# Routing of token tile 0 set inside the output projection's last block, tile 1's behind it

## The chip, the cores and the metric

The kernel runs on one core of one Trainium2 chip. The metric is the device time of one execution in microseconds (us), from runs of the whole program; lower is better.

## What is computed

A two-layer encoder over 256 tokens with 1024 features. Each layer is attention, an output projection added to the residual rows `h`, and then a hierarchical mixture of experts: 4 groups of 8 experts, of which each token takes one group and two experts in it. The choice has to be known before the experts start, since their inputs are gathered by it. Cut to this:

```python
def hierarchical_moe(x, w_group, b_group, w_router, b_router, w_gate, w_up, w_down):
    group_logits = (xt @ w_group) + b_group
    g_top_p, g_idx = lax.top_k(jax.nn.softmax(group_logits, axis=-1), 1)
    group_onehot = one_hot(g_idx[:, 0], N_GROUPS)
    expert_logits = einsum('td,dge->tge', xt, w_router) + b_router
    sel_logits = einsum('tge,tg->te', expert_logits, group_onehot)
    e_top_p, e_idx = lax.top_k(softmax(sel_logits, axis=-1), TOP_K_IN_GROUP)
    ...
    for g in range(N_GROUPS):
        h = silu(einsum('td,edf->tef', xt, w_gate[g])) * einsum('td,edf->tef', xt, w_up[g])
        y = y + einsum('tef,efd->td', h * combine[:, g, :, None], w_down[g])

for layer in range(DEPTH):
    h = h + attention(...) @ w_o
    h = h + hierarchical_moe(rms_norm(h, ffn_norm[layer]), ...)
return rms_norm(h, final_norm)
```

## The kernel before

The 256 tokens lie in two tiles of 128 (`t` = 0 and 1). The weights stream from HBM through a ring of 12 slots of 2 MB each, by DMAs that SyncE (SP) issues when a slot has been freed; GpSimd (POOL) counts the frees, in an order written out by hand, and also works out each tile's 1/rms (`norm`). All the orders on the engines are written out by hand, with semaphores between the engines; the number of loops is small, the expert part being a loop of eight laps, each of four experts.

The stage around the change stands between attention and the experts, once in each layer:

- PE, `project_out(layer, i)`: block `i` is tile `i // 2`, half `i % 2` of the 1024 columns: eight matmuls of 128 x 512, accumulated in one PSUM bank. Blocks 0 and 1 are tile 0, 2 and 3 tile 1.
- VectorE (DVE), `add_attention(layer, i)` (L1043): adds a finished block to `h`.
- PE, `transpose_rows` (L1318): 8 transposes of a tile's rows, tile 0 and then tile 1; ScalarE (ACT, L809) copies the first four of a tile from PSUM to `xT`, DVE (L971) the other four.
- PE, the router's logits (L1462): eight matmuls for a tile, each two instructions, in two halves of the array's columns; DVE copies the result (L1056); PE adds the two halves (L1477, the fold), which needs `half_done` of both tiles.
- DVE, `route`: the logits scaled and biased (L1062), the largest group (L1067), its index (L1072), the other groups masked (L1074, L1078), the largest experts (L1085), their indices (L1090): each step is issued for both tiles in turn, and then waited for once (`link`). Then the one-hot rows (L1093), `member` (L1096), and, after PE has counted the tokens ahead (L1490), the places (L1108) and the first gather's rows (L1135, L1144).
- PE, `start_sums` (L1472): `h` into the accumulator banks, 12 matmuls between the fold and the counting, 4 behind it. They are in PE's queue ahead of the counting matmuls:

```python
                start_sums(0, 0, 4)
                start_sums(1, 0, 2)

                pe.wait_ge(member_done, layer + 1)
```

The stage ends with the first gather (L1515). The tiles' 1/rms comes from ACT's square of the rows (L800) and POOL (L716, L719). Work buffers of the choice (`logit`, `gtop8`, ...) lie in `oT`, which also holds the attention output that the projection reads.

Of the kernel before, what the change touches and what calls it, by code (L numbers as in the profile page):

```python
# [24 lines left out]
ALU = mybir.AluOpType  # L25
# [3 lines left out]
P = 128  # L29
# [206 lines left out]
def build(nc, x, first_in_, small_in, w_a, w_moe0, w_b, w_moe1, final_norm, out):  # L236
    w_moe = (w_moe0, w_moe1)
    ctx = ExitStack()
    with ctx:
# [95 lines left out]
        tiny = cutter(flat_o[:, D:2 * D], D)  # L335
# [3 lines left out]
        gne = tiny(T * NG).rearrange("p (t n) -> p t n", t=T)  # L339
        gexp = tiny(T * NG).rearrange("p (t n) -> p t n", t=T)  # L340
        gsum = tiny(T)
        oh = tiny(2 * T * EXP).rearrange("p (r t n) -> p r t n", r=2, t=T)
# [359 lines left out]
        def _(pool):  # L702
# [8 lines left out]
            def norm(n):  # L711

                for t in range(T):
# [41 lines left out]
            norm(1)  # L755
# [23 lines left out]
            norm(3)  # L779
# [166 lines left out]
        def _(dve):  # L946
# [16 lines left out]
            def store_transposed(n, gains, done=xt_dve):  # L963

                for t in range(T):
                    dve.wait_ge(xt_psum, T * (n - 1) + t + 1)
                    for gi, dst in gains:
                        src = ps[:, xt_bank(n, t) + 1, :].rearrange("p (k q) -> p k q", k=4)
                        d = dst[:, 4:8, P * t:P * (t + 1)]
                        if gi is None:  # L970
                            last = V.tensor_copy(d, src)  # L971
                        else:
                            last = V.tensor_tensor(d, src, bc(gain[:, gi, 4:8].unsqueeze(2), 2, P), ALU.mult)
                    last.then_inc(done, 1)
# [71 lines left out]
            for i in range(4):  # L1046
                add_attention(0, i)

# [3 lines left out]

            def route(layer):
                for t in range(T):
                    dve.wait_ge(half_psum, T * layer + t + 1)
                    V.tensor_copy(lgT[:, t, :], ps[:, B_LOGIT[t], 0:P]).then_inc(half_done, 1)  # L1056
                dve.wait_ge(lg_psum, layer + 1)
                lg = ps[:, 4, 0:T * 64].rearrange("p (t n) -> p t n", t=T)[:, :, 0:NLOG]

                dve.wait_ge(rstd_done, T * (2 + 2 * layer))  # L1060
                for t in range(T):
                    last = V.scalar_tensor_tensor(out=logit[:, t, :], in0=lg[:, t, :],  # L1062
                                                  scalar=ss[:, 2, t:t + 1], in1=rbias[:, layer, :],
                                                  op0=ALU.mult, op1=ALU.add)
                link(last)
                for t in range(T):
                    last = V.max(gtop8[:, t, :], logit[:, t, 0:NPAD])  # L1067
                link(last)
                V.tensor_tensor(gexp[:, :, :], logit[:, :, 0:NG], spread(gtop8[:, :, 0:1], NG), ALU.subtract
                                ).then_inc(gsub_done, 1)  # L1070
                for t in range(T):
                    last = V.max_index(idx8[:, 0, t, :], gtop8[:, t, :], logit[:, t, 0:NPAD])  # L1072
                link(last)
                link(V.tensor_tensor(gne[:, :, :], bc(iota[:, 0:NG].unsqueeze(1), 1, T),  # L1074
                                     spread(idx8[:, 0, :, 0:1], NG), ALU.not_equal))

                for t in range(T):
                    last = V.scalar_tensor_tensor(out=among[:, t, :].rearrange("p (g e) -> p g e", g=NG),  # L1078
                                                  in0=bc(gne[:, t, :].unsqueeze(2), 2, NE),
                                                  scalar=OTHER_GROUP,  # L1080
                                                  in1=logit[:, t, NPAD:].rearrange("p (g e) -> p g e", g=NG),
                                                  op0=ALU.mult, op1=ALU.add)
                link(last)
                for t in range(T):
                    last = V.max(etop8[:, t, :], among[:, t, :])  # L1085
                link(last)
                V.tensor_tensor(e2.unsqueeze(2), etop8[:, :, 1:2], etop8[:, :, 0:1], ALU.subtract
                                ).then_inc(gsub_done, 1)
                for t in range(T):
                    last = V.max_index(idx8[:, 1, t, :], etop8[:, t, :], among[:, t, :])  # L1090
                link(last)
# [34 lines left out]
            def moe(layer, before):  # L1126
                store_transposed(1 + 2 * layer, [(None, xT)])
# [160 lines left out]
            for i in range(1, 4):  # L1288
                add_attention(1, i)
            moe(1, its)  # L1290
# [14 lines left out]
        def _(pe):  # L1305
# [7 lines left out]
            def transpose_rows(n):  # L1313

                for t in range(T):
                    rows_stand(pe, n, t)
                    for k in range(KD):
                        last = nc.tensor.transpose(ps[:, xt_bank(n, t) + k // 4, P * (k % 4):P * (k % 4 + 1)],  # L1318
                                                   h[:, t, P * k:P * (k + 1)], ident)
                    last.then_inc(xt_psum, 1)  # L1320
# [129 lines left out]
            for i, m0 in enumerate((6, 6, 6, 0)):  # L1450
# [314 lines left out]
```

## Time and profile before

| | |
|---|---|
| time, median of 3 runs | 1083.62 us (1083.56 to 1085.22) |
| the profiled execution's own time | 1084.96 us |
| its span, first to last instruction | 1082.1 us |
| PE, DVE, ACT, POOL busy | 79%, 15%, 20%, 2% of the span |
| DMA's main queue | 94.1% of 16 engines' span |
| mean granted TensorE clock | 0.909 |

Busy shares are averages over a span with different limits in its stages. A busy PE is one with a matmul in its pipeline, whose ends are modelled. The clock is the share of full speed that was granted. The chain of work that ended last names, for each moment, what the end of the execution hung on.

### The profile page before, as it was taken

The page shows a single profiled execution, that of the slowest core. Times are in us where ns is not written, and L with a number is a line of the kernel's source. Part 1 is how long each engine was busy: PE and PEld are TensorE (multiplying, and loading weights), DVE is VectorE, ACT ScalarE, POOL GpSimd, SP SyncE. Part 2 cuts the span into 40 slices and gives each one's busy share as a digit, 9 for nine tenths or more (in the row PEclk, how much of TensorE's full clock was granted, in tenths as well). Part 3 has the DMA queues.
Part 4 walks back from the last instruction along what each step waited for, and adds up shares of the span by engine and source line. Part 5 has one row for each costly group of instructions (what it writes and reads, how often), then busy time and mean ns, then how long its engine had stood idle before and what let it go on. Part 6 is the DMA issues. An engine that isn't in the chain of part 4 may idle for free.

```text
span 1082.1 us, 23111 instructions
## 1 busy us (share of the span) xinstructions
PE 855.5 (79%) x10032; PEld 518.9 (48%) x10032; DVE 162.9 (15%) x510; ACT 212.4 (20%) x489; POOL 16.3 (2%) x39
## 2 busy tenths in 40 slices
PE   9999999965867766666879999996584857766686
PEld 4787465633534443434545546653252534433343
DVE  1334230100000000000113613110010000100001
ACT  1122131220211112020212513212020201111021
POOL 0000000000000000000001000000000000000000
PEclk9999999988888888887999999998797988888898
DMA  9981679999999999999999967999999999999997
GB/s 382 427 385 65 253 293 433 441 438 429 431 429 434 446 429 431 431 434 420 432 423 428 430 245 298 427 437 443 434 431 426 436 441 434 431 429 436 420 427 296
DMA packets 19465, 433.85 MB, mean 401 GB/s; under 512 B 2160, under 2 KB 2416, under 8 KB 6000
## 3 DMA queue, kind: packets, MB, share of 16 engines
q1 hardware_dynamic: 19440, 433.51, 94.1%
q8 instruction: 17, 0.28, 0.1%
q14 instruction: 8, 0.07, 0.0%
HBM read 432.45 MB, written 1.05 MB: 401 GB/s over the span
## 4 chain that ended last, share of the span: by engine, by line
DMA 63%; PE 33%; DVE 2%; issue 1%; ACT 0%; SPq 0%; DVEq 0%; ACTq 0%; POOLq 0%
DMA ring<-in_w_moe 63%; PE ps L1386 5%; PE ps L1370 5%; PE ps L1532 5%; PE ps L1596 3%; PE ps L1338 3%; PE ps L1620 3%; PE ps L1515 2%; PE ps L1502 1%; PE ps L1311 1%; PE ps L1562 1%; PE ps L1692 1%; PE ps L1435 1%; PE ps L1423 1%; PE ps L1318 1%
## 5 line engine op out<-in xcount | busy, mean ns | idle before, releaser
L1532 PE MATMUL ps<-ring,xT 128*32 128x256 f32 x4096 | 268.6, 407 | 99.5 <-SPq L579 61.6
L1532 PEld LDWEIGHTS ps<-ring,xT 128*32 128x32 f32 x4096 | 128.8, 116 | 207.1 <-SPq L579 66.4
L1596 PE MATMUL ps<-ring,hT 128*32 128x256 f32 x2048 | 141.2, 421 | 103.9 <-SPq L579 85.7
L1596 PEld LDWEIGHTS ps<-ring,hT 128*32 128x32 f32 x2048 | 66.6, 119 | 170.4 <-issue 114.4
L1173 DVE TENSOR_TENSOR sil<-sil,ps 128x128 f32<-128x128 f32 x64 | 18.4, 288 | 570.2 <-ACT sil L875 570.2
L1515 PE MATMUL ps<-oT,h 128*128 128x128 f32 x512 | 79.5, 294 | 1.1 <-DVE oT L1144 0.7
L1502 PE MATMUL ps<-oT 32*128 32x256 f32 x1024 | 73.3, 400 | 8.1 <-ACT oT L878 8.1
L878 ACT ACTIVATE oT<-ps 128x256 f32<-128x256 f32 x64 | 24.5, 383 | 278.5 <-PE ps L1596 278.5
L1515 PEld LDWEIGHTS ps<-oT,h 128*128 128x128 f32 x512 | 64.1, 193 | 27.0 <-issue 19.4
L875 ACT ACTIVATE sil<-ps 128x128 f32<-128x128 f32 x64 | 17.7, 277 | 287.4 <-PE ps L1532 287.4
L866 ACT ACTIVATE xT<-ps,par 128x128 f32<-128x128 f32 x128 | 47.0, 367 | 102.4 <-PE ps L1515 98.6
L1502 PEld LDWEIGHTS ps<-oT 32*128 32x128 f32 x1024 | 46.3, 184 | 37.8 <-issue 20.7
L1370 PE MATMUL ps<-ring,oT 128*128 128x512 f32 x128 | 56.9, 597 | 0.4 <-DVE oT L1247 0.4
L1386 PE MATMUL ps<-xT,ring 128*128 128x256 f32 x256 | 56.9, 381 | 0.0
L1386 PEld LDWEIGHTS ps<-xT,ring 128*128 128x128 f32 x256 | 48.2, 190 | 7.7 <-issue 1.5
L1311 PE MATMUL ps<-par 128*128 128x256 f32 x192 | 50.0, 397 | 0.0
L1135 DVE TENSOR_TENSOR oT<-par,rank 128x128 f32<-128x128 f32 x68 | 16.1, 277 | 177.1 <-PE ps L1515 177.1
L1311 PEld LDWEIGHTS ps<-par 128*128 128x128 f32 x192 | 33.9, 189 | 13.0 <-issue 9.8
L1370 PEld LDWEIGHTS ps<-ring,oT 128*128 128x128 f32 x128 | 23.7, 190 | 28.5 <-issue 28.5
L1562 PEld LDWEIGHTS ps<-par,oT 128*32 128x32 f32 x1024 | 33.1, 120 | 7.7 <-issue 4.0
L1562 PE MATMUL ps<-par,oT 128*32 128x128 f32 x1024 | 36.7, 286 | 0.0
L1338 PE MATMUL ps<-ring,oT 128*128 128x512 f32 x64 | 29.0, 612 | 0.2 <-DVE oT L983 0.2
(142 smaller groups left out, 460.2 us busy)
## 6 DMA issues: line engine op xcount, KB each, us to landing
ring<-in_w_moe SPq DMA_DIRECT2D x16, 4096.0 KB, 19.1
ring<-in_w_moe SPq DMA_DIRECT2D x26, 2048.0 KB, 24.8
ring<-in_w_moe SPq DMA_DIRECT2D x20, 1024.0 KB, 18.7
ring<-in_w_a SPq DMA_DIRECT2D x7, 2048.0 KB, 20.2
ring<-in_w_b SPq DMA_DIRECT2D x4, 2048.0 KB, 35.2
ring<-in_w_moe SPq DMA_DIRECT2D x14, 512.0 KB, 28.3
ring<-in_first SPq DMA_DIRECT2D x1, 1536.0 KB, 9.1
h<-in_x SPq DMA_DIRECT2D x2, 512.0 KB, 14.6
```

Source lines behind the costliest of these rows:

```text
L866: nc.scalar.activation(xg[:, k, :], ps[:, B_XG[k % 2], 0:QUAD * CAP], ACT.Copy, scale=gain[:, gi, k:k + 1]).then_inc(xg_done, 1)
L878: nc.scalar.activation(yq, ps[:, B_Y, 0:D // 4], ACT.Copy).then_inc(y_act, 1)
L1311: MM(ps[:, bank, 2 * P:4 * P], ident, par[:, 0:2 * P], start=True, stop=True)
L1338: return MM(ps[:, 4 + 2 * half + t, :], xTa[:, k, P * t:P * (t + 1)], wv, start=k == 0, stop=k == KD - 1)
L1370: last = MM(ps[:, WO_BANKS[layer][i], :], oT[:, m, P * t:P * (t + 1)], w[:, m, :], start=m == 0, stop=m == KD - 1)
L1386: last = MM(ps[:, j, 0:SEQ], w[:, k, c0:c0 + P], xT[:, k, :], start=k == 0, stop=k == KD - 1)
L1502: last = MM(acc[:, t, c, :], selT[r, e % 2, t, :], yq[r, :], start=False, stop=False, skip_group_check=True)
L1515: last = MM(ps[:, B_XG[k % 2], 0:QUAD * CAP], h[:, t, P * k:P * (k + 1)], selg[:, t, :], start=t == 0, stop=t == T - 1)
L1532: last = MM(ps[CAP * j:CAP * (j + 1), B_GU, 0:2 * P].rearrange("p (u f) -> p u f", u=2), xg[:, kk, CAP * e:CAP * (e + 1)], w[:, k, :, P * ...
L1562: last = MM(ps[CAP * c:CAP * (c + 1), B_SEL, at:at + P], selg[:, t, CAP * (e0 + x):CAP * (e0 + x + 1)], ident, start=True, stop=True, skip ...
L1596: last = MM(ps[CAP * c:CAP * (c + 1), B_Y, 0:256], hT[:, b, CAP * j:CAP * (j + 1)], w[:, j, 256 * c:256 * (c + 1)], start=j == 0, stop=j = ...
L1620: last = MM(ps[:, 6 + i % 2, :], xT[:, k, P * t:P * (t + 1)], w[:, k, :], start=k == 0, stop=k == KD - 1)
```

## The change

Within the last block of the projection (block 3, tile 1's second half) PE now runs tile 0's routing work: the 8 transposes ahead of the block, its logits after two of the block's eight matmuls, and its fold after four. DVE makes tile 0's choice (`choose(layer, 0)`) between the additions of blocks 2 and 3. Tile 1's transposes, logits, fold and choice follow the block alone; the steps that take both tiles (the two subtractions for the exponentials, the one-hot rows and what comes after) stand behind them. Tile 1's first four transposes wait only for block 2's addition. POOL works out tile 0's 1/rms before it waits for block 3. The work buffers move to columns of `oT` that only tile 0's blocks read. Cut to its core:

```diff
--- before.py
+++ after.py
-        tiny = cutter(flat_o[:, D:2 * D], D)
+        tiny = cutter(oT[:, KD // 2, 0:P], P)
...
-            def norm(n):
-
-                for t in range(T):
+            def norm(n, tiles=range(T)):
+
+                for t in tiles:
...
             for i in range(2):
                 free(wo_psum, 3 + i)
-            norm(1)
+                norm(1, (i,))
...
             for i in range(2):
                 free(wo_psum, 4 + 3 + i)
-            norm(3)
+                norm(3, (i,))
...
+            def choose(layer, t):
+
+                n = 1 + 2 * layer
+                dve.wait_ge(xt_psum, T * (n - 1) + t + 1)
+                V.tensor_copy(xT[:, 4:8, P * t:P * (t + 1)],
+                              ps[:, xt_bank(n, t) + 1, :].rearrange("p (k q) -> p k q", k=4)).then_inc(xt_dve, 1)
+                dve.wait_ge(half_psum, T * layer + t + 1)
+                V.tensor_copy(lgT[:, t, :], ps[:, B_LOGIT[t], 0:P]).then_inc(half_done, 1)
+                dve.wait_ge(rstd_done, T * n + t + 1)
+                dve.wait_ge(lg_psum, T * layer + t + 1)
+                link(V.scalar_tensor_tensor(out=logit[:, t, :], in0=ps[:, 4, 64 * t:64 * t + NLOG],
+                                            scalar=ss[:, 2, t:t + 1], in1=rbias[:, layer, :],
+                                            op0=ALU.mult, op1=ALU.add))
+                link(V.max(gtop8[:, t, :], logit[:, t, 0:NPAD]))
+                if t == T - 1:
+                    V.tensor_tensor(gexp[:, :, :], logit[:, :, 0:NG], spread(gtop8[:, :, 0:1], NG), ALU.subtract
+                                    ).then_inc(gsub_done, 1)
+                link(V.max_index(idx8[:, 0, t, :], gtop8[:, t, :], logit[:, t, 0:NPAD]))
+                link(V.tensor_tensor(gne[:, t, :], iota[:, 0:NG], bc(idx8[:, 0, t, 0:1], 1, NG), ALU.not_equal))
+                link(V.scalar_tensor_tensor(out=among[:, t, :].rearrange("p (g e) -> p g e", g=NG),
...
+                link(V.max(etop8[:, t, :], among[:, t, :]))
...
+                link(V.max_index(idx8[:, 1, t, :], etop8[:, t, :], among[:, t, :]))
...
-            for i in range(4):
+            for i in range(3):
                 add_attention(0, i)
+            choose(0, 0)
+            add_attention(0, 3)
 
             def route(layer):
...
+                choose(layer, 1)
...
-            for i in range(1, 4):
+            for i in range(1, 3):
                 add_attention(1, i)
+            choose(1, 0)
+            add_attention(1, 3)
             moe(1, its)
...
+            def transpose_rows(n, t):
+
+                for k in range(KD):
+                    if k % 4 == 0:
+                        if n == 2:
+                            pe.wait_ge(added[t], 2)
+                        else:
+                            pe.wait_ge(h_done, 4 * (n // 2) + 2 * t + k // 4 + 1)
+                    last = nc.tensor.transpose(ps[:, xt_bank(n, t) + k // 4, P * (k % 4):P * (k % 4 + 1)],
+                                               h[:, t, P * k:P * (k + 1)], ident)
+                last.then_inc(xt_psum, 1)
+
+            def logits(layer, t):
+
+                xt_stands(1 + 2 * layer, t)
...
+                last.then_inc(half_psum, 1)
+
+            def add_halves(layer, t):
+
+                pe.wait_ge(half_done, T * layer + t + 1)
+                MM(ps[:, 4, 64 * t:64 * t + NLOG], lgT[:, t, :], fold, start=True, stop=True,
+                   skip_group_check=True).then_inc(lg_psum, 1)
...
-            for i, m0 in enumerate((6, 6, 6, 0)):
-                project_out(0, i, None, m0)
+            for i in range(3):
+                project_out(0, i, None, 6)
+
+            def finish_projection(layer, its=None):
+
+                transpose_rows(1 + 2 * layer, 0)
+                project_out(layer, 3, its, 0, 2)
+                logits(layer, 0)
+                project_out(layer, 3, its, 2, 4)
+                add_halves(layer, 0)
+                project_out(layer, 3, its, 4)
+
+            pe.wait_ge(prepared, 1)
+            finish_projection(0)
 
             def moe(layer, before):
-                transpose_rows(1 + 2 * layer)
-                pe.wait_ge(prepared, 1)
-                for t in range(T):
-                    xt_stands(1 + 2 * layer, t)
...
+                transpose_rows(1 + 2 * layer, 1)
+                logits(layer, 1)
...
-                pe.wait_ge(half_done, T * (layer + 1))
-                for t in range(T):
-                    last = MM(ps[:, 4, 64 * t:64 * t + NLOG], lgT[:, t, :], fold, start=True, stop=True,
-                              skip_group_check=True)
-                last.then_inc(lg_psum, 1)
+                add_halves(layer, 1)
...
-            pe.wait_ge(h_done, 4 + 1)
-            project_out(1, 3, its)
+            finish_projection(1, its)
             moe(1, its)
```

PE, layer 0, from the third block's last matmuls to the first fold, as issued before (L1370 is the projection, L1318 the transposes, L1462 the logits, L1477 the folds):

```order
L1370 MATMUL ps<-ring,oT 128x512 x5
L1370 MATMUL ps<-ring,oT 128x512 [waits landed7]
L1370 MATMUL ps<-ring,oT 128x512 x7
L1318 MATMUL ps<-par,h 128x128 [waits h_done]
L1318 MATMUL ps<-par,h 128x128 x7
L1318 MATMUL ps<-par,h 128x128 [waits h_done]
L1318 MATMUL ps<-par,h 128x128 x7
L1462 MATMUL ps<-xT,par 64x128 [waits xt_dve,xt_act,prepared]
L1462 MATMUL ps<-xT,par 64x128 x7
L1462 MATMUL ps<-xT,par 64x128 [waits xt_dve,xt_act]
L1462 MATMUL ps<-xT,par 64x128 x7
L1477 MATMUL ps<-par,oT 128x40 [waits half_done]
```

The same place of the changed kernel (L1384 is the projection, L1315 the transposes, L1325 the logits, L1333 the fold):

```order
L1315 MATMUL ps<-par,h 128x128 [waits h_done,prepared]
L1315 MATMUL ps<-par,h 128x128 x3
L1315 MATMUL ps<-par,h 128x128 [waits h_done]
L1315 MATMUL ps<-par,h 128x128 x3
L1384 MATMUL ps<-ring,oT 128x512 [waits landed7]
L1384 MATMUL ps<-ring,oT 128x512
L1325 MATMUL ps<-xT,par 64x128 [waits xt_dve,xt_act]
L1325 MATMUL ps<-xT,par 64x128 x7
L1384 MATMUL ps<-ring,oT 128x512 x2
L1333 MATMUL ps<-par,oT 128x40 [waits half_done]
L1384 MATMUL ps<-ring,oT 128x512 x4
L1315 MATMUL ps<-par,h 128x128 [waits h_done]
```

Half of the work that stood behind the block's eight matmuls now stands ahead of them and among them. The last row is the first of tile 1's transposes; behind it come three more, four with a wait of their own on the last addition, the logits and the fold.

DVE, layer 0, from the additions to the first index search, before (L1043 is the addition, L971 the copy of the transposes, L1056 that of the logits):

```order
L1043 TENSOR_TENSOR h<-h,ps 128x512 [waits wo_psum] x4
L971 COPY xT<-ps 128x4x128 [waits xt_psum] x2
L1056 COPY oT<-ps 128x128 [waits half_psum] x2
L1062 SCALAR_TENSOR_TENSOR oT<-ps,ss,par 128x40 [waits rstd_done,lg_psum]
L1062 SCALAR_TENSOR_TENSOR oT<-ps,ss,par 128x40
L1067 MAX oT<-oT 128x8 [waits vchain]
L1067 MAX oT<-oT 128x8
```

And in the changed kernel (L1041 is the addition, L1052 and L1055 the two copies, L1058 the scaled logits, L1061 to L1076 the steps of the choice), from behind the third addition to tile 1's two copies:

```order
L1052 COPY xT<-ps 128x4x128 [waits xt_psum]
L1055 COPY oT<-ps 128x128 [waits half_psum]
L1058 SCALAR_TENSOR_TENSOR oT<-ps,ss,par 128x40 [waits lg_psum,rstd_done]
L1061 MAX oT<-oT 128x8 [waits vchain]
L1065 MAX_INDEX idx<-oT 128x8 [waits vchain]
L1066 TENSOR_TENSOR oT<-par,idx 128x4 [waits vchain]
L1067 SCALAR_TENSOR_TENSOR oT<-oT 128x32 [waits vchain]
L1072 MAX oT<-oT 128x8 [waits vchain]
L1076 MAX_INDEX idx<-oT 128x8 [waits vchain]
L1041 TENSOR_TENSOR h<-h,ps 128x512 [waits wo_psum,vchain]
L1052 COPY xT<-ps 128x4x128 [waits xt_psum]
L1055 COPY oT<-ps 128x128 [waits half_psum]
```

The fourth addition now stands behind the whole of tile 0's choice, and each step of the choice serves one tile.

## Rows read from the trace of the kernel before

**Rows 1.** Page, the chain that ended last: shares of the span by engine

```profile
DMA 63%; PE 33%; DVE 2%; issue 1%; ACT 0%; SPq 0%; DVEq 0%; ACTq 0%; POOLq 0%
```

**Rows 2.** The chain in order of time: start us, us, what

```profile
147.95 1.16 PE ps L1515 x8
...
200.09 33.57 DMA ring<-in_w_moe
...
657.13 1.16 PE ps L1515 x8
...
709.40 33.08 DMA ring<-in_w_moe
```

**Rows 3.** Timeline, layer 0's stage: start us, us, engine, line [idle before]

```profile
129.79 8.32 PE L1370 MATMUL ps<-ring,oT 128*128 128x512 f32 x19
...
137.95 2.04 PE L1318 MATMUL ps<-par,h 128*128 128x128 f32 x16
...
138.15 0.69 DVE L1043 TENSOR_TENSOR h<-h,ps 128x512 f32<-128x512 f32 x1 [6.18 <-PE ps L1370]
138.19 0.33 SPq L677 DMA_DIRECT2D ring<-in_w_moe  x1
...
139.02 0.69 DVE L971 COPY xT<-ps 128x512 f32<-128x512 f32 x1 [0.18 <-PE ps L1318]
...
139.92 2.04 PE L1462 MATMUL ps<-xT,par 128*64 128x128 f32 x32
...
141.99 0.29 DVE L1056 COPY oT<-ps 128x128 f32<-128x128 f32 x1 [0.64 <-PE ps L1462]
142.01 0.55 POOL L719 TENSOR_TENSOR ss<-ss,expo 128x1 f32<-128x1 f32 x1
...
142.34 0.64 PE L1477 MATMUL ps<-par,oT 128*128 128x40 f32 x4 [0.38 <-DVE oT L1056]
...
142.80 2.92 PE L1472 MATMUL ps<-h,par 128*128 128x128 f32 x24
```

**Rows 4.** The chain, 142.9 to 148 us: DVE's steps for both tiles, then the counting

```profile
143.01 0.44 DVE oT L1062 x2
...
143.47 0.25 DVE oT L1067 x2
...
143.91 0.30 DVE idx L1072 x3
...
144.44 0.31 DVE oT L1078 x2
...
144.77 0.30 DVE oT L1085 x2
...
145.25 0.34 DVE idx L1090 x3
...
146.30 0.30 PE ps L1490 x5
```

**Rows 5.** Groups by shape, 143 to 149 us, DVE: busy us, mean ns of one

```profile
L1062 DVE SCALAR_TENSOR_TENSOR oT<-ps,ss,par 128x40 f32<-128x40 f32 x2 | 0.4, 254 | 0.7 <-PE ps L1477 0.7
...
L1072 DVE FIND_INDEX8 idx<-oT 128x8 uint32<-128x8 f32 x2 | 0.3, 160 | 0.0
L1078 DVE SCALAR_TENSOR_TENSOR oT<-oT 128x32 f32<-128x32 f32 x2 | 0.3, 191 | 0.0
L1085 DVE MAX8 oT<-oT 128x8 f32<-128x32 f32 x2 | 0.3, 188 | 0.0
```

**Rows 6.** Windows: stretch, us, PE, PEld, DVE, ACT, POOL busy, granted clock, DMA share, GB/s

```profile
225.00:226.00 1.00, 0.20 (x2) 0.01 (x1) 0.00 (x0) 0.37 (x1) 0.00 (x0) 1.00 0.76 328
229.00:230.00 1.00, 0.00 (x0) 0.00 (x0) 0.00 (x0) 0.00 (x0) 0.00 (x0) 0.50 0.61 262
239.00:240.00 1.00, 1.00 (x8) 0.92 (x8) 0.00 (x0) 0.30 (x1) 0.00 (x0) 0.95 0.61 262
149.00:150.00 1.00, 0.99 (x9) 0.68 (x12) 0.17 (x1) 0.56 (x3) 0.00 (x0) 1.00 0.00 0
```

More of the change, by code:

```diff
@@ L969, in store_transposed @@
                         d = dst[:, 4:8, P * t:P * (t + 1)]
[L970 to L973, printed above, removed]
+                        last = V.tensor_tensor(d, src, bc(gain[:, gi, 4:8].unsqueeze(2), 2, P), ALU.mult)
                     last.then_inc(done, 1)
@@ L1044, in add_attention @@
                                 ).then_inc(h_done, 1)
-            for i in range(4):
-                add_attention(0, i)
             def spread(x3, n):
                 return bc(x3, 2, n)
-            def route(layer):
-                for t in range(T):
[L1055 to L1060, printed above, removed]
-                for t in range(T):
[L1062 to L1091, printed above, removed]
@@ L1126, in moe @@
             def moe(layer, before):
-                store_transposed(1 + 2 * layer, [(None, xT)])
                 route(layer)
@@ L1311, in warm @@
                     MM(ps[:, bank, 2 * P:4 * P], ident, par[:, 0:2 * P], start=True, stop=True)
[L1313 to L1320, printed above, removed]
+            def transpose_rows(n, t):
[10 more added lines that the diff above has]
+                xt_stands(1 + 2 * layer, t)
+                for i in range(KD // 2):
+                    for u in range(2):
+                        k0 = A_ROUTER + (KD * layer + 2 * i + u) * NLOG
+                        last = MM(ps[DH * u:DH * (u + 1), B_LOGIT[t], 0:P], par[:, k0:k0 + DH],
+                                  xT[:, 2 * i + u, P * t:P * (t + 1)], start=i == 0,
+                                  stop=i == KD // 2 - 1, skip_group_check=True)
+                last.then_inc(half_psum, 1)
[3 more added lines that the diff above has]
+                   skip_group_check=True).then_inc(lg_psum, 1)
             def xt_stands(n, t):
@@ L1449, in _ @@
             pe.wait_ge(o_done, PAIRS)
-            for i, m0 in enumerate((6, 6, 6, 0)):
-                project_out(0, i, None, m0)
-            def moe(layer, before):
-                transpose_rows(1 + 2 * layer)
-                pe.wait_ge(prepared, 1)
-                for t in range(T):
-                    xt_stands(1 + 2 * layer, t)
-                    for i in range(KD // 2):
-                        for u in range(2):
-                            k0 = A_ROUTER + (KD * layer + 2 * i + u) * NLOG
-                            last = MM(ps[DH * u:DH * (u + 1), B_LOGIT[t], 0:P], par[:, k0:k0 + DH],
-                                      xT[:, 2 * i + u, P * t:P * (t + 1)], start=i == 0,
-                                      stop=i == KD // 2 - 1, skip_group_check=True)
-                    last.then_inc(half_psum, 1)
+            for i in range(3):
[9 more added lines that the diff above has]
+            finish_projection(0)
+            def moe(layer, before):
+                transpose_rows(1 + 2 * layer, 1)
+                logits(layer, 1)
                 def start_sums(t, c0, c1):
@@ L1606, in _ @@
             its = pe.snap(n1 * NQ)
-            transpose_rows(2)
+            for t in range(T):
+                transpose_rows(2, t)
             def project_q(i, k0=0, k1=KD):
```

12 lines of the change are left out of this document (10 added, 2 removed).

## The prediction

> **What bounds the kernel now.** I read the shares of the chain first: 63% DMA, 33% PE, 2% DVE [rows 1]. The chain in order of time says where: from the first gather at 147.95 the work is PE's until 200.09, then the expert weights' DMAs, and the same again from 657.13 and 709.40 [rows 2]. So a microsecond lost or won in either layer's routing moves that layer's first laps, the DMAs that they release, and the end. Is there slack in the DMAs? In the microsecond ahead of the restart their share is 0.00 [rows 6]: the ring is full and waits for PE's first frees. A delay of the gather is thus passed on whole, once in each layer.
>
> Then I read the stage itself. Layer 0's last projection matmuls end where the transposes start, at 137.95, and the first gather starts at 147.95: 10.0 us. What the reader is to see in [rows 3] is that PE has almost no hole in the first 4 us: the projection runs unbroken, 16 transposes follow (2.04 us), then 32 logit instructions (2.04 us) from 139.92. The addition of block 3 (138.15, 0.69 us) and the copies of `xT` (139.02, 0.69 us) pass while PE works on the other tile. The first real waits are for the logits' copy (0.38 us before the fold at 142.34), and for DVE's chain of small steps after 143.01, which ends in the counting at 146.30 [rows 4].
>
> **The change, part by part.** All times in us; layer 0, and layer 1 has the same orders.
>
> *What moves into the block.* Half of the transposes, 2.04 / 2 = 1.02; half of the logits, 2.04 / 2 = 1.02; half of the fold. From the fold's start at 142.34 to the sums' end at 142.80 + 2.92 = 145.72 there are 4 + 24 instructions in 3.38, so 0.12 each, and two are 0.24 [rows 3]. PE is busy through the block, so I add all: 2.28. The block ends at 137.95 + 2.28 = 140.23. Do the moved parts wait there? A projection matmul is two of the 0.43 instructions (19 in 8.32, rounded by the window's ends), two matmuls are 1.7. Behind the transposes a copy takes 0.69 and behind the logits 0.29 with some 0.1 of hand-over, so both are covered. Block 1's addition is covered by block 2's last two matmuls.
>
> *What is left behind the block, counted from its end.* Addition of block 3 done at 0.20 + 0.69 = 0.89 (138.15 against 137.95); hand-over 0.05 as from the copies' end to the next engine in the same rows (0.94). Tile 1's first four transposes run meanwhile, the other four then take 0.51 (1.45). Copies: 0.05 + 0.69 (2.19); hand-over 0.05, logits 1.02 (3.26); their copy ends 0.32 later, as 142.28 against 139.92 + 2.04 (3.58); fold 0.06 later (3.64), so at 143.87. DVE's scaled logits came 0.67 behind the fold's start before, with two instructions more; 0.43 now. That makes 144.30, against 143.01: **1.29 later**. In short, tile 0's PE work had covered tile 1's addition and copies for nothing; now it is paid in the block, and PE stands idle for both.
>
> *What DVE's chain gains.* Each step served two tiles, the second following while the first drained. One tile's step costs one instruction's duration, so splitting does not halve it. Pair against single [rows 4, 5]: 0.44 - 0.254 = 0.19; 0.30 - 0.160 = 0.14 (first search); 0.31 - 0.191 = 0.12; 0.30 - 0.188 = 0.11; for the first largest and the second search I take their twins' 0.10 and 0.15. Sum 0.81. `member` would thus be 1.29 - 0.81 = 0.48 late.
>
> *What PE's queue does to that.* The counting matmuls stand behind 12 matmuls of `start_sums` (24 instructions). Before, these ended at 145.72 and PE waited for `member` until 146.30. Now the fold starts at 143.87, and 2 + 24 instructions of 0.12 end at 147.0: the counting is 0.7 late, and the wait for `member` is gone, replaced by one for the sums. From there to the gather nothing changes.
>
> So +0.7 in each layer. The bounds: if the sums did not hold the counting, +0.48; if inserting costs nothing in the block at all, 0.7 - 2.28 = -1.6; at the upper end, +0.5 more for three re-entries into the projection and the extra waits, estimated from the 0.38 to 0.4 us that one missed hand-over shows [rows 3], so +1.2.
>
> *1/rms of tile 1.* POOL finished at 142.56, that is 2.52 after the start of tile 1's copies (139.02 + 1.02 = 140.04) [rows 3]. Now it ends at 1.50 + 2.52 = 4.02 behind the block, the logits are wanted at 4.07: a tie where 0.45 was free. Each 0.1 over costs 0.1.
>
> *DMAs.* The free of a slot that let the transfers of 138.19 go follows block 3, so it is 2.28 late, and the load ahead for lap 1, which waits for tile 1's logits, some 1.5 late. Both are hidden by the idle DMAs ahead of the restart. If that cover were gone they would queue up directly with lap 0's traffic and cost up to what overlaps, under 1. I take 0.
>
> Sum: 2 x 0.7 = +1.4. The profiled execution took 1084.96, which is 1.3 above the median, so it would read 1086.4; for the median, 1083.62 + 1.4 = **1085.0**. A measurement can tell about 0.2%, 2.2 us, from no change, so this counts as none.
>
> **A rule weighed.** PE in this stage waits 0.38 for the logits' copy [rows 3] and 0.58 for `member` (145.72 to 146.30). If the wish is to shorten such holes, the pieces of DVE's work should be smaller; here they are already single small instructions, and the second tile's cost 0.1 to 0.2 each. The Trainium skill (Perfetto Trace Analysis, Optimizing Scalar/DVE Operations) says that where these engines aren't saturated but cause bubbles on others, breaking their instructions up may let work finish sooner. By it the change gains 0.81 a layer on DVE; by the rows PE gives back 1.29.
>
> **Rivals.**
>
> *Free insertion (faster).* If transposes and logits slid under the long 512-column matmuls, the block would not grow. For it: they are small. Against: the 19 projection instructions fill their 8.32 without a hole, and 16 transposes fill 2.04 when alone [rows 3]. It decides for faster by over 0.2% once more than 1.8 of the 2.28 vanish in each layer; fully free it gives 1083.6 - 3.2 = 1080.4. Chance 8%.
>
> *Nothing lost, nothing won.* The hand-overs are shorter than I take them, and DVE's singles shorter: +0.1 a layer, 1083.8. Chance 13%.
>
> *DVE late for block 3's addition (slower).* The whole choice of tile 0 stands ahead of it on DVE, and behind it wait PE's second four transposes, ACT's square and POOL. Tile 0's fold starts 1.02 + 1.7 + 1.02 + 1.7 = 5.5 into 9.2, DVE's steps start 0.43 later and need about 1.8 (2.6 for both, less 0.8), so they are done some 1.5 before the block ends. If they or a hand-over ran 1.5 to 2.5 over, or 1/rms became the bound, 0.5 to 1.5 a layer more: 1086.5 to 1088, say 1087. Chance 10%.
>
> *The clock (slower).* Through this stage the granted clock is full, 2.4 GHz. It falls to 0.50, 1.2 GHz, by 229, after PE stopped in the microsecond from 225, and is back only in the microsecond from 239 [rows 6]. If tile 1's exposed waits brought such a fall at PE's work, with half of those 10 us spent working, 5 us at half speed would lose 2.5 in each layer: 1085.0 + 5.0 = 1090.0 (an estimate). Against: the new holes are 0.4 and 0.8 long, with work between, and PE stood idle longer in that stretch from 225. Chance 4%.
>
> **How the numbers follow.** My forecast, +0.4 to +1.2 a layer, has the other 65%. The range takes in little change below and the upper bound (2.4) with the runs' own spread (1.7 us) above: 1083.0 to 1087.2; it leaves out free insertion, most of the clock case and part of the late addition. Faster by over 0.2%: 8%. Slower by over 0.2%: 4% for the clock, 8% of the late addition's 10, 11% of the forecast's upper end: 23%. Within: 69%.
>
> **What the profile after would show.** Right: the time from block 2's end to block 3's end grows from 6.9 to about 9.2 in both layers, projection instructions still 0.43; behind the block PE waits twice that it did not before, some 0.4 for the last addition and 0.8 for the copies; the step on tile 1's scaled logits about 4.1 behind the block's end; no wait for `member` ahead of the counting, which follows `start_sums` directly; the gather about 0.7 later than 147.95 and 1.4 later than 657.13. DMA's pause before the restart stays. Wrong: a block that grows by less than 2; a wait of the last addition on DVE's own chain; POOL's 1/rms as the releaser of tile 1's scaled logits; a clock under 1.00 between 140 and 200.

## The result: 0.25% slower

The changed kernel took 1086.76 us in the median of 14 runs (1085.12 to 1088.14), the kernel before 1084.09 in 14 runs beside it (1083.55 to 1085.22). The ratio is 1.0025, with a 95% interval of 1.0018 to 1.0032, so +2.7 us, between 2.0 and 3.5. It lies inside the stated range, but nearer to its upper end, and twice as far from no change as the 1.4 us that were forecast: the interval's lower end, 2.0, is above 1.4.

The profiled execution took 1086.57 us, its span is 1084.7. The chain that ended last divides as before:

```profile
DMA 64%; PE 32%; DVE 2%; issue 1%; SPq 1%; ACT 0%; DVEq 0%; POOLq 0%; ACTq 0%
```

The chain in order of time (start us, us, what) answers to [rows 2]. The profile starts 0.33 us early against that of before, at the projection's additions already, so what counts are distances in it:

```profile
148.68 1.16 PE ps L1527 x8
...
200.82 34.36 DMA ring<-in_w_moe
...
659.66 1.16 PE ps L1527 x8
...
711.94 33.21 DMA ring<-in_w_moe
```

The timeline of layer 0's stage, which answers to [rows 3] (L1041 is the addition, L1315 the transposes, L1325 the logits, L1333 a fold, L1058 the scaled logits, L1488 `start_sums`, L1502 the counting, L1384 the projection):

```profile
130.75 1.04 PE L1315 MATMUL ps<-par,h 128*128 128x128 f32 x8
...
130.95 0.69 DVE L1041 TENSOR_TENSOR h<-h,ps 128x512 f32<-128x512 f32 x1 [1.03 <-PE ps L1384]
...
131.63 1.88 PE L1384 MATMUL ps<-ring,oT 128*128 128x512 f32 x4
...
133.44 1.09 PE L1325 MATMUL ps<-xT,par 128*64 128x128 f32 x16
...
134.46 1.98 PE L1384 MATMUL ps<-ring,oT 128*128 128x512 f32 x4
...
136.28 0.31 PE L1333 MATMUL ps<-par,oT 128*128 128x40 f32 x2
...
136.42 3.68 PE L1384 MATMUL ps<-ring,oT 128*128 128x512 f32 x8
...
138.20 0.18 DVE L1076 FIND_INDEX8 idx<-oT 128x8 uint32<-128x32 f32 x1
...
139.94 0.60 PE L1315 MATMUL ps<-par,h 128*128 128x128 f32 x4
...
140.21 0.69 DVE L1041 TENSOR_TENSOR h<-h,ps 128x512 f32<-128x512 f32 x1 [1.82 <-PE ps L1384]
...
140.95 0.66 PE L1315 MATMUL ps<-par,h 128*128 128x128 f32 x4 [0.41 <-DVE h L1041]
...
141.65 0.69 DVE L1052 COPY xT<-ps 128x512 f32<-128x512 f32 x1 [0.75 <-PE ps L1315]
...
142.49 1.09 PE L1325 MATMUL ps<-xT,par 128*64 128x128 f32 x16 [0.88 <-DVE xT L1052]
...
143.62 0.29 DVE L1055 COPY oT<-ps 128x128 f32<-128x128 f32 x1 [1.28 <-PE ps L1325]
143.64 0.55 POOL L720 TENSOR_TENSOR ss<-ss,expo 128x1 f32<-128x1 f32 x1
...
143.96 0.41 PE L1333 MATMUL ps<-par,oT 128*128 128x40 f32 x2 [0.38 <-DVE oT L1055]
...
144.21 2.92 PE L1488 MATMUL ps<-h,par 128*128 128x128 f32 x24
144.50 0.26 DVE L1058 SCALAR_TENSOR_TENSOR oT<-ps,ss,par 128x40 f32<-128x40 f32 x1 [0.59 <-PE ps L1333]
...
146.75 0.22 DVE L1089 TENSOR_TENSOR member<-oT 128x64 bf16<-128x64 f32 x1
...
147.03 0.29 PE L1502 MATMUL ps<-member,counting 128*128 128x32 bf16 x5
```

What the reader is to see: within the block PE never waits, and tile 0's choice is done (138.20 + 0.18 = 138.38) 1.8 us ahead of the last addition. Behind the block there are two waits of PE that were not there before, 0.41 for the addition and 0.88 for the copies.

I measure the stage from the start of block 2's addition to the first gather. Before, it is 147.95 - 131.28 = 16.67 us in layer 0 and 16.66 in layer 1; after, 148.68 - 130.95 = 17.73 and 659.66 - 641.93 = 17.73. **So +1.06 us in layer 0 and +1.07 in layer 1**, where 0.7 was forecast. It splits in three: block 3 (addition to addition) 9.26 instead of 6.87, +2.39; from there to tile 1's scaled logits 4.29 instead of 4.86, -0.57; from there to `member` 2.25 instead of 3.01, -0.76. From `member` to the gather it is 1.93 in both.

### The profile page after: what moved, and what is told of

Same layout as the page of the kernel before. It is cut to its first block, busy times and chain, and to the rows that moved or that the text cites. A ratio compares the mean times of both kernels' runs of the same rounds, so it can differ in the third digit from the quotient of the medians.

```text
span 1084.7 us, 23117 instructions
## 1 busy us (share of the span) xinstructions
PE 866.7 (80%) x10032; PEld 522.2 (48%) x10032; DVE 164.2 (15%) x512; ACT 212.6 (20%) x489; POOL 16.3 (2%) x39
## 3 DMA queue, kind: packets, MB, share of 16 engines
HBM read 432.45 MB, written 1.05 MB: 400 GB/s over the span
## 4 chain that ended last, share of the span: by engine, by line
DMA 64%; PE 32%; DVE 2%; issue 1%; SPq 1%; ACT 0%; DVEq 0%; POOLq 0%; ACTq 0%
DMA ring<-in_w_moe 63%; PE ps L1384 5%; PE ps L1400 5%; PE ps L1544 4%; PE ps L1608 3%; PE ps L1633 3%; PE ps L1352 2%; PE ps L1527 2%; PE ps L1514 1%; PE ps L1305 1%; DMA ring<-in_first 1%; PE ps L1574 1%; PE ps L1705 1%; PE ps L1449 1%; PE ps L1437 1%
## 5 line engine op out<-in xcount | busy, mean ns | idle before, releaser
L1544 PE MATMUL ps<-ring,xT 128*32 128x256 f32 x4096 | 274.5, 414 | 95.6 <-SPq L580 55.8
L1514 PE MATMUL ps<-oT 32*128 32x256 f32 x1024 | 77.7, 420 | 8.1 <-ACT oT L879 8.1
L1527 PE MATMUL ps<-oT,h 128*128 128x128 f32 x512 | 81.7, 299 | 1.1 <-DVE oT L1136 0.7
L1514 PEld LDWEIGHTS ps<-oT 32*128 32x128 f32 x1024 | 48.7, 194 | 41.2 <-issue 23.4
L1384 PE MATMUL ps<-ring,oT 128*128 128x512 f32 x128 | 58.2, 600 | 0.4 <-DVE oT L1239 0.4
L1384 PEld LDWEIGHTS ps<-ring,oT 128*128 128x128 f32 x128 | 23.2, 190 | 26.0 <-issue 26.0
```

Source lines behind the costliest of these rows:

```text
L1384: last = MM(ps[:, WO_BANKS[layer][i], :], oT[:, m, P * t:P * (t + 1)], w[:, m, :], start=m == 0, stop=m == KD - 1)
L1514: last = MM(acc[:, t, c, :], selT[r, e % 2, t, :], yq[r, :], start=False, stop=False, skip_group_check=True)
L1527: last = MM(ps[:, B_XG[k % 2], 0:QUAD * CAP], h[:, t, P * k:P * (k + 1)], selg[:, t, :], start=t == 0, stop=t == T - 1)
L1544: last = MM(ps[CAP * j:CAP * (j + 1), B_GU, 0:2 * P].rearrange("p (u f) -> p u f", u=2), xg[:, kk, CAP * e:CAP * (e + 1)], w[:, k, :, P * ...
```

## The experiments

Each was built from the kernel before or the changed one by the edit shown. Ratios are to the kernel before, run beside it on the same chip, whose median was 1084.1 to 1084.2 each time. "Stage" is the distance defined above, and "first wait" is the distance from layer 0's gather to the end of the first long wait for DMAs (before: 200.09 + 33.57 - 147.95 = 85.71 us).

| kernel | median us | ratio, 95% interval | stage, layer 0, 1 | first wait |
|---|---|---|---|---|
| before (as in the rows) | 1084.09 | 1 | 16.67, 16.66 | 85.71 |
| changed | 1086.76 | 1.0025 (1.0018, 1.0032) | 17.73, 17.73 | 86.50 |
| layer0_only | 1086.00 | 1.0014 (1.0006, 1.0023) | 17.74, 16.72 | 86.29 |
| layer1_only | 1085.18 | 1.0010 (1.0001, 1.0019) | 16.72, 17.72 | 85.43 |
| after_again | 1086.46 | 1.0022 (1.0013, 1.0031) | 17.73, 17.72 | 85.50 |
| pair_choice | 1087.45 | 1.0031 (1.0018, 1.0043) | 18.40, 18.40 | 86.20 |
| transposes_only | 1085.32 | 1.0012 (1.0003, 1.0021) | 17.10, 17.09 | 85.30 |
| transposes_twice | 1088.01 | 1.0037 (1.0023, 1.0050) | 18.61, 18.61 | 86.02 |
| sums_behind | 1095.52 | 1.0104 (1.0089, 1.0120) | 21.2, 22.0 | 85.7 |
| split_folds | 1083.63 | 0.9995 (0.9986, 1.0004) | 16.32, 16.33 | 86.11 |
| late_free | 1084.11 | 0.9998 (0.9989, 1.0007) | 16.67, 16.65 | 85.75 |
| before_again, before_third | 1084.02, 1084.68 (one run each) | | 16.67, 16.65; 16.65, 16.66 | 85.20, 85.90 |
| after_third | 1086.36 (one run) | | 17.73, 17.71 | 85.98 |

### Does each layer cost the same, and is the delay passed on?

layer0_only and layer1_only keep the change in one layer and give the other the order of before. The core of the edit, for layer 0 alone:

```diff
             def finish_projection(layer, its=None):
+                if layer == 1:
+                    if layer:
+                        pe.wait_ge(h_done, 4 + 1)
+                    project_out(layer, 3, its)
+                    return
...
-                transpose_rows(1 + 2 * layer, 1)
-                logits(layer, 1)
+                first = 1 if layer == 0 else 0
+                for t in range(first, T):
+                    if first == 0:
+                        pe.wait_ge(h_done, 4 * layer + 2 * (t + 1))
+                    transpose_rows(1 + 2 * layer, t)
+                for t in range(first, T):
+                    logits(layer, t)
```

> The change in layer 0 alone; layer 1 in the order of before. Theory A (the stage's price, passed on whole): the stage of layer 0 from block 2's end to the first gather grows by 1.06 us as in the profile after, layer 1's by nothing; the time is 1.1 us above before, ratio 1.0010. Theory B (the DMAs' stretch after layer 0's second lap, which took 34.36 us against 33.57 in the profiles, is part of the change): 1.1 + 0.8 = 1.9 us above before, ratio 1.0018, and the first long wait for DMAs is again 34.3 or more.

> The change in layer 1 alone. Theory A: 1.1 us above before, ratio 1.0010, layer 1's first gather late by 1.1 against its block 2, layer 0 as before. Theory B: the same 1.1 here, since the stretch stands behind layer 0; the two layers' kernels then don't cost the same.

The stage is +1.07 in layer 0 and +0.06 in layer 1 for the first kernel, the other way round for the second. The ratios, +1.5 us (0.6 to 2.5) and +1.1 us (0.1 to 2.1), both hold the 1.1 of theory A. They add up to 2.6, as the whole change has it. The first also fits theory B's 1.9, and its first wait is long (34.16 us for its row of DMAs, where theory B wanted 34.3); more on that below.

transposes_twice issues tile 0's transposes a second time, ahead of block 3 (the second writes the same values):

```diff
-                transpose_rows(1 + 2 * layer, 0)
+                transpose_rows(1 + 2 * layer, 0, 2)
                 project_out(layer, 3, its, 0, 2)
```

> The changed kernel with tile 0's eight transposes issued twice ahead of block 3 (the second writes the same values). Theory (what is put into the block costs its PE time, and the gather's delay is passed on whole): the block is 1.02 longer in each layer, 2.0 us above the changed kernel, 4.2 above before, ratio 1.0039. Rival (the ring's DMAs absorb part of a delay): less than 1 us above the changed kernel.

Its timeline of PE:

```profile
130.65 1.91 PE L1315 MATMUL ps<-par,h 128*128 128x128 f32 x16
...
132.40 1.88 PE L1384 MATMUL ps<-ring,oT 128*128 128x512 f32 x4
```

The second eight take 0.87 us (the projection starts 1.75 behind the transposes, against 131.63 - 130.75 = 0.88), the stage grows by 0.88 in both layers, and the ratio goes from 1.0025 and 1.0022 to 1.0037. What is put into the block costs its PE time in full, with nothing of it swallowed by the long matmuls beside it; that it reaches the end is the likelier reading, since the medians moved by 1.3 to 1.6 us for 1.76, but the intervals alone wouldn't show it.

### What is exposed when only the transposes move

transposes_only starts from the kernel before: tile 0's transposes go ahead of block 3 and their copy ahead of the last addition; logits, folds and the choice in pairs stay behind.

```diff
             for i, m0 in enumerate((6, 6, 6, 0)):
+                if i == 3:
+                    transpose_rows(1, (0,))
                 project_out(0, i, None, m0)
...
-                transpose_rows(1 + 2 * layer)
+                transpose_rows(1 + 2 * layer, (1,))
```

> Only tile 0's transposes move ahead of block 3; logits, folds and the choice stand behind it, for both tiles, as before. Theory (PE time in the block counts in full, a hole is filled by what is left): block 1.03 longer; behind it the addition is exposed (0.4 of wait), the copies are covered by tile 0's logits; the scaled logits come 4.7 us behind the block's end against 5.06 before; +0.67 in each layer, 1.3 us above before, ratio 1.0012. Rival (inserted work is part free, or the holes' fills cost nothing): below +0.3 in each layer, 1.0005 or less.

```profile
131.60 0.69 DVE L1043 TENSOR_TENSOR h<-h,ps 128x512 f32<-128x512 f32 x1 [1.03 <-PE ps L1383]
...
139.34 0.69 DVE L1043 TENSOR_TENSOR h<-h,ps 128x512 f32<-128x512 f32 x1 [6.18 <-PE ps L1383]
...
140.09 0.66 PE L1331 MATMUL ps<-par,h 128*128 128x128 f32 x4 [0.34 <-DVE h L1043]
...
140.68 2.04 PE L1477 MATMUL ps<-xT,par 128*64 128x128 f32 x32
```

The addition's wait appears (0.34), the copies' doesn't, since tile 0's logits start at once behind the transposes. The stage is +0.43 in both layers, not +0.67: the block grew by 0.87 (139.34 - 131.60 = 7.74, against 6.87) and not by 1.03 (a unit of 8 transposes costs 0.87 in a row of matmuls that never stops; of [rows 3] I had taken half of 2.04, which holds a last drain), and the tail from the last addition to the gather shrank by 0.44. The time, +1.3 us by the ratio (0.3 to 2.3), fits either.

### What DVE's early choice gives

pair_choice keeps PE and POOL as changed, but DVE makes only tile 0's two copies early and then all the steps for both tiles in pairs:

```diff
-                dve.wait_ge(rstd_done, T * n + t + 1)
-                dve.wait_ge(lg_psum, T * layer + t + 1)
...
                 if t == T - 1:
...
+                    choose_both(layer)
+            def choose_both(layer):
+                n = 1 + 2 * layer
+                dve.wait_ge(rstd_done, T * (n + 1))
+                dve.wait_ge(lg_psum, T * (layer + 1))
+                for t in range(T):
+                    last = V.scalar_tensor_tensor(out=logit[:, t, :], in0=ps[:, 4, 64 * t:64 * t + NLOG],
+                                                  scalar=ss[:, 2, t:t + 1], in1=rbias[:, layer, :],
+                                                  op0=ALU.mult, op1=ALU.add)
+                link(last)
```

> PE and POOL as in the changed kernel; DVE copies tile 0's transposes and logits early, but makes the choice for both tiles in pairs behind block 3, as before. Theory (DVE's gain is one instruction's duration for each step): the time from the scaled logits to member is 3.0 us again, not 2.25, so the gather is 0.76 later than in the changed kernel, in each layer: 1.5 us above it, 3.6 above before, ratio 1.0034. Rival (the early choice gains nothing since the sums hold the counting matmuls anyway): as the changed kernel, 1.0020.

Its chain, and then the groups of the changed kernel in the same stretch (mean ns of one), beside which [rows 4] and [rows 5] stand:

```profile
144.35 0.44 DVE oT L1065 x2
...
147.34 0.24 DVE member L1106
```

```profile
L1058 DVE SCALAR_TENSOR_TENSOR oT<-ps,ss,par 128x40 f32<-128x40 f32 x1 | 0.3, 258 | 0.6 <-PE ps L1333 0.6
...
L1072 DVE MAX8 oT<-oT 128x8 f32<-128x32 f32 x1 | 0.2, 194 | 0.0
...
L1061 DVE MAX8 oT<-oT 128x8 f32<-128x8 f32 x1 | 0.2, 170 | 0.0
```

From the scaled logits to `member` are 2.99 us again, and the stage is 0.67 longer than in the changed kernel (a little was won ahead of it: with no step of the choice ahead of it on DVE, the last addition starts 140.07 - 139.87 = 0.20 behind the block's end, not 140.21 - 139.94 = 0.27). So by the profile DVE's early choice is a gain of some 0.7 us a layer, and the rule weighed in the prediction holds for DVE by itself; the price is paid on PE. The time went the same way but doesn't show it by itself: 1.0031 against 1.0025 and 1.0022 is 0.7 and 1.0 us, for 1.3 in the two stages, and the intervals overlap.

### What start_sums does in the stage

sums_behind moves all of `start_sums` behind the counting matmuls:

```diff
                 add_halves(layer, 1)
-                start_sums(0, 0, 4)
-                start_sums(1, 0, 2)
...
                 last.then_inc(rank_psum, 1)
-                start_sums(1, 2, 4)
+                start_sums(0, 0, 4)
+                start_sums(1, 0, 4)
```

> The changed kernel with all of start_sums behind the counting matmuls. Theory of the prediction (PE's queue holds the counting by 0.2 us): the counting starts up to 0.2 earlier after member, but 12 more matmuls (1.46 us of PE) now stand between the counting and the first gather, where 1.1 of hole is left after 4: they must all be done before the gather at 1.65 behind the counting, and 4.1 us of them are not, so the gather is about 2.6 later in each layer: 5 us above the changed kernel. It tells whether start_sums is work that the choice hides (then this), or work with slack elsewhere (then no change).

```profile
147.12 0.32 PE ps L1499 x5
147.44 4.93 PE ps L1488 x32
152.37 0.89 PE ps L1525 x8
```

The windows of the same stretch (stretch, us, PE, PEld, DVE, ACT, POOL busy, granted clock, DMA share, GB/s):

```profile
145.00:146.00 1.00, 0.00 (x0) 0.00 (x0) 0.86 (x7) 0.21 (x1) 0.00 (x0) 1.00 1.07 438
146.00:147.00 1.00, 0.00 (x0) 0.00 (x0) 0.90 (x8) 0.46 (x2) 0.00 (x0) 0.78 0.97 397
147.00:148.00 1.00, 0.88 (x8) 0.88 (x9) 0.85 (x7) 1.00 (x1) 0.00 (x0) 0.50 1.05 430
...
149.00:150.00 1.00, 1.00 (x7) 1.00 (x7) 0.78 (x8) 0.00 (x0) 0.18 (x1) 0.52 0.00 0
150.00:151.00 1.00, 1.00 (x11) 1.00 (x11) 0.08 (x1) 0.00 (x0) 0.00 (x0) 1.00 0.00 0
```

Two things follow. First, `member` stands as far behind block 2's addition as in the changed kernel (15.81 against 15.80), and so does the counting behind `member` (0.28 in both, and 0.28 in the kernel before). The sums therefore did not hold the counting in the changed kernel, and that term of my sum is gone. It is near a tie, though: in its timeline above they end (144.21 + 2.92 = 147.13, a modelled end) just as `member` is ready, and the chain that ended last runs through them there and not through DVE's steps:

```profile
144.38 2.75 PE ps L1488 x24
```

Only the run without the sums shows that they cost nothing. Second, the price was larger than expected, 3.5 and 4.3 us a layer instead of 2.6, and by the ratios the kernel is some 8.6 us above the changed one, where 5 was expected. (The arithmetic in my expectation is muddled; what it comes to is that sums without cover delay the gather.) The clock is the reason for the difference: PE had nothing to do for 2.66 us behind the fold, the granted clock fell from full, 2.4 GHz, to half, 1.2 GHz, and came back only in the microsecond from 150. 32 sums took 4.93 us, where at full clock, by 24 in 2.92, they take 3.9. In layer 1 it fell earlier, in the microsecond from 658, and lasted into that from 665, though the hole was the same 2.66 us:

```profile
658.00:659.00 1.00, 0.15 (x2) 0.03 (x1) 0.68 (x5) 0.04 (x1) 0.00 (x0) 0.77 0.94 385
```

PE still worked in the first 0.15 us of that microsecond, so in layer 1 the clock fell within 0.9 us of the fold's end; in layer 0 it was still 1.00 in the microsecond from 145, and the fold had ended at 144.04 + 0.41 = 144.45. The same hole behind the same work thus met the fall at different points, and its length alone doesn't give the cost. The Trainium skill (TensorE: Matmul & The Clock Gate, HAM oscillation) says that idle time between bursts of matmuls throws PE back to the lower level; this trace agrees, with 0.50.

### Is the rest the DMAs'?

1.06 and 1.07 make 2.13; the kernels differ by 2.7 (2.0 to 3.5) and 2.4 (1.4 to 3.4). Both intervals hold 2.13, so the times alone don't show that anything is missing. But in the first pair of profiles the first wait differs as well, 86.50 against 85.71. The repeats change nothing in the kernels; late_free delays, in the kernel before, the transfers into the projection's last slot, which the change delays:

```diff
-            for i in range(2):
-                free(wo_psum, 3 + i)
+            free(wo_psum, 3)
             norm(1)
+            pool.wait_ge(half_psum, T)
+            free(wo_psum, 4)
```

> The changed kernel once more. Theory A: 2.1 us above before, ratio 1.0020, and the first long wait for DMAs (34.36 us in the profile after) comes out at another length, since it is the DMAs' own spread. Theory B: 2.7 to 2.9 us above, and the wait is again about 34.3.

> The kernel before once more, for its profile. Theory A: the wait of 33.57 us at 200 also varies here by some tenths of a microsecond, and the first matmuls' start (the changed kernel's profile was 0.3 us early from the start) too. Theory B: both come out as in the first profile, within 0.1.

> The kernel before a third time, for the spread of the first long wait. Theory A: between 85.2 and 86.5 us from the gather to its end. Theory B: below 85.8.

> The changed kernel a third time. Theory A: between 85.2 and 86.5 us, anywhere. Theory B: above 85.8.

> The kernel before with POOL freeing the projection's last slot in layer 0 only behind tile 1's logits: the transfers that went at 138.19 go at about 142.6, later than in the changed kernel; no compute step moves. Theory A (the idle DMAs ahead of the restart hide it, and the first long wait varies by itself): no change, ratio 1.000, from the gather to the end of the first long wait for DMAs 85.2 to 85.7 us as in the kernel before. Theory B (the late transfers disturb what follows): 86.0 us or more there, and 0.5 to 1 us above before.

The first wait's chain row in the four kernels in turn, late_free, before_again, after_again, after_third:

```profile
199.71 33.62 DMA ring<-in_w_moe
```

```profile
199.89 33.07 DMA ring<-in_w_moe
```

```profile
200.88 33.37 DMA ring<-in_w_moe
```

```profile
201.43 33.84 DMA ring<-in_w_moe
```

The distance from the gather to the end of that wait is 85.2, 85.7 and 85.9 for the kernel before, 85.5, 86.0 and 86.5 for the changed one: it spreads by 0.7 and 1.0 us with nothing changed, and the two overlap. The stretch of 34.36 us did not come back either (33.37 and 33.84). late_free's first transfer went at 141.69, which is 3.9 us later than in the kernel before, counted from the start of block 2's addition (in the changed kernel it is 2.3), with 85.75 and a ratio of 0.9998: the late free costs nothing that can be seen. Over all profiles the kernels that change layer 0's block come out at 85.9 on average (eight, 85.3 to 86.5) and those that don't at 85.7 (six, 85.2 to 86.1). That is 0.3 us, less than the spread of one and the same kernel. It would fit the 0.3 to 0.6 us by which the two medians exceed the stages, but nothing shows that these are more than noise, and no run shows a cause. I leave it open.

### A version that fills a hole instead

split_folds starts from the kernel before. PE adds tile 0's halves in the hole in which it waited for tile 1's copy, and DVE scales each tile's logits as its fold ends:

```diff
-                pe.wait_ge(half_done, T * (layer + 1))
                 for t in range(T):
-                    last = MM(ps[:, 4, 64 * t:64 * t + NLOG], lgT[:, t, :], fold, start=True, stop=True,
-                              skip_group_check=True)
-                last.then_inc(lg_psum, 1)
+                    pe.wait_ge(half_done, T * layer + t + 1)
+                    MM(ps[:, B_LOGIT[t], 64 * t:64 * t + NLOG], lgT[:, t, :], fold, start=True, stop=True,
+                       skip_group_check=True).then_inc(lg_psum, 1)
```

> The kernel before with the folds released one by one: PE adds tile 0's halves while DVE still copies tile 1's logits, tile 1's fold goes to the other bank, and DVE scales each tile's logits as its fold ends; nothing moves into the block. Theory (only what fills a hole that is there anyway is free): tile 1's fold has two instructions fewer ahead of it, tile 0's scaled logits are out of the way, so the pair ends 0.3 us earlier and the gather follows: 0.3 in each layer, 0.6 us below before, ratio 0.9994, seen in the profile as the time from the block's end to the gather, 9.7 instead of 10.0. Rival (the hand-over from PE to DVE sets it): no change within 0.1.

```profile
137.78 2.04 PE L1317 MATMUL ps<-par,h 128*128 128x128 f32 x16
...
141.72 0.87 PE L1476 MATMUL ps<-par,oT 128*128 128x40 f32 x4
...
142.24 0.26 DVE L1061 SCALAR_TENSOR_TENSOR oT<-ps,ss,par 128x40 f32<-128x40 f32 x1
...
142.69 0.26 DVE L1061 SCALAR_TENSOR_TENSOR oT<-ps,ss,par 128x40 f32<-128x40 f32 x1 [0.20 <-PE ps L1476]
```

The first fold starts 3.94 behind the transposes' start, not 4.39, and the gather (147.44) 9.66 behind it, not 10.00. The stage is 0.35 and 0.33 shorter in the layers, as expected. The time, 1083.63 against 1084.11, agrees in size, -0.5 us, but its interval (-1.5 to +0.4) takes in no change. By the profile's stages it is the best of the kernels; by the time it is not shown to be faster than the kernel before. Than the changed kernel it is: the intervals of the two ratios lie apart.

## Why the prediction was half right

**The direction and the mechanism held.** The change costs time, once in each layer, since tile 0's PE work had covered tile 1's addition and copies; the waits that it forecast, some 0.4 and 0.8, came at 0.41 and 0.88 (measured 1.06 a layer in all, repeated in three profiles). The size was too small: 1.4 for both layers against 2.13 by the stages, and 2.7 (2.4 in after_again) by the medians. Term by term, for layer 0:

- *What moves into the block*, 2.28: measured 2.39, addition to addition. That it came so near is luck, since two errors cancel. The pieces on PE sum to less when they follow one another: 8 transposes 0.87 instead of 1.02, the logits 1.02 as forecast, the fold 0.15 instead of 0.24, 2.04 in all. But the projection's own 16 instructions took 7.15 instead of 6.87, and that 0.28 the forecast had only in its upper bound. The chain's rows of the three parts, against 0.43 for each instruction in an unbroken row:

```profile
131.79 1.72 PE ps L1384 x4
...
134.53 1.91 PE ps L1384 x4
...
136.59 3.52 PE ps L1384 x8
```

  Behind the transposes nothing is lost, behind the logits 0.19, behind the fold 0.09; why, no run shows. The last 0.07 is that the last addition starts 0.27 behind the block's end instead of 0.20.
- *What is left behind the block*: this is **the mis-sized step**. From the start of the addition to the scaled logits the forecast's own numbers give 4.07 - 0.20 = 3.87; measured 144.50 - 140.21 = 4.29. The hand-overs were taken at 0.05 each and the PE work at its rate in a running row. Exposed they cost more: four transposes and the hand-over to the copies 0.70 (140.95 to 141.65) instead of 0.51 + 0.05 = 0.56; copies to logits 0.84 (to 142.49) instead of 0.74; logits to their copy 1.13 (to 143.62) instead of 1.05; fold to scaled logits 0.54 (143.96 to 144.50) instead of 0.43. That is 0.14 + 0.10 + 0.08 + 0.11 = 0.43, of which 0.01 comes back between that copy and the fold. transposes_only shows such an exposed hand-over by itself, the addition's, at 0.34 of waiting.
- *What DVE's chain gains*, 0.81: measured 0.76; pair_choice took it back and lost 0.74 in the chain.
- *PE's queue*, +0.23 on top of DVE's 0.48: wrong. With `member` 1.06 late the sums were done in time, as sums_behind shows, so the term is 0. Its error had hidden half of that of the step above, so that the forecast's 0.7 is nearer to the 1.06 than its mechanism deserved: without the term the sum is 0.48 a layer, and 0.11 + 0.42 + 0.05, from the three points above, make that 1.06.
- *1/rms of tile 1*: POOL ended at 144.19, the scaled logits came at 144.50: the tie did not bind.
- *DMAs*: taken as 0; late_free agrees for the late free. By 0.3 to 0.6 us the medians exceed the stages, which their intervals allow; what lies behind it, if anything, stays open.

Of the signs named ahead, the block's growth, the two waits and the missing wait for `member` came as forecast, the last as the tie told above. The step on tile 1's scaled logits did not: it came 144.50 - 139.94 = 4.56 behind the block's end, not 4.1. Read off as a time, layer 0's gather at 148.68 is 0.73 later than 147.95, just what was forecast; that is chance, since this profile ran 0.33 us early.

The rivals: free insertion is refuted by transposes_twice and by the block itself, 2.39 longer. The last addition was not held up by tile 0's choice; there were 1.8 us to spare where I had 1.5. The clock stayed full through the changed kernel's stage, as its windows show (columns as above):

```profile
140.00:150.00 10.00, 7.95 (x73) 6.79 (x72) 6.44 (x34) 5.10 (x9) 0.93 (x3) 1.00 0.72 264
650.00:660.00 10.00, 7.96 (x69) 6.40 (x68) 5.74 (x29) 3.33 (x6) 0.74 (x2) 1.00 0.70 264
```

sums_behind shows that the mechanism exists, with a hole of 2.66 us; the holes of the changed kernel's stage, none over 0.88, didn't bring it in any of its three profiles. I gave "slower by over 0.2%" 23%; yet the upper bound of 1.2 a layer, from exposed hand-overs, held the measured 1.06, which by itself gives 2.1, the very border.

## What to carry to other kernels

Before moving work ahead, look at what it covers where it stands: 2.0 us of PE work, moved into a block in which PE was never idle, made the block 2.4 us longer and bought 0.6 us of tail and 0.8 us of another engine's chain. When a chain of small steps between engines loses its cover, count each hand-over from a row in which it is exposed, not from a row in which the next piece was already queued: here the difference was 0.43 us over four of them. The cheap gain is the other way round: put into a hole what waits behind it anyway, as the fold in split_folds, which shortened the stage by 0.3 us a layer (too little for the time to show).

## What the runs showed that I had not expected

- `start_sums`, 24 small matmul instructions with slack, keep PE's clock up: with them behind the counting, there is a hole of 2.66 us and a granted clock of 0.50 for some 3 us in layer 0 and 7 us in layer 1.
- Eight transposes cost 0.87 us when they stand in a running row of matmuls, and four that stand behind a wait take 0.70 us to reach the next engine.
- The end of the first long wait for DMAs, counted from the gather, differs by 0.7 and 1.0 us between profiles of one kernel (three each) whose stage lengths repeat within 0.02 us.
